# Causal attention computed for two heads at a time in 64-row halves of the array

### What does this kernel compute?

```python
q = (rms_norm(x_q, q_norm_g) @ w_uq).reshape(B, S, 4, 192)
q_nope, q_rope = q[..., :128], q[..., 128:]
q_rope = apply_rope(q_rope, cos[:, :, None, :], sin[:, :, None, :])
kv = (rms_norm(x_kv, kv_norm_g) @ w_ukv).reshape(B, S, 4, 256)
k_nope, v = kv[..., :128], kv[..., 128:]
k_rope = apply_rope(k_rope_raw, cos, sin)      # 64 wide, one for all heads
s = (einsum('bqhd,bkhd->bhqk', q_nope, k_nope)
     + einsum('bqhr,bkr->bhqk', q_rope, k_rope)) * 192 ** -0.5
p = softmax(where(pos_q >= pos_k, s, min), axis=-1)
o = einsum('bhqk,bkhd->bqhd', p, v)
```

### What does the change do?

Attention takes the heads in pairs. A step is one key block for both heads. Rows 0 to 63 of the array work for one head while rows 64 to 127 work for the other: each 128-row product of unrotated scores and of values is made of two 64-row halves, and the heads swap halves for the second ("crossed") one. The query is now rotated itself, so that the rotary part is 64 rows for each head, and both heads' parts lie in the two halves at once. One exponential covers the 1024 columns of both heads; the scores have two slots of two banks instead of four banks. The first two score steps come ahead of the last three projections of the middle stage and are not followed by value matmuls there; the two late query projections are moved out of attention. The last three value steps of a group use all 128 rows. TensorE itself waits for its own halves to have ended ahead of a crossed part. The tables of sine and cosine are made on GpSimd, and the first six chunks of the next group have a bank each.

```diff
+ROPE_LEFT = {9: 5, 10: 10}
 
 CHUNK, SECOND = 0, 1
 MIDDLE = ([(CHUNK, i) for i in range(6, 11)]
           + [(SECOND, 0), (SECOND, 1), (CHUNK, 11), (SECOND, 2), (SECOND, 3), (CHUNK, 12),
-             (SECOND, 4), (SECOND, 5), (CHUNK, 13), (SECOND, 6), (SECOND, 7), (CHUNK, 14),
-             (SECOND, 8), (SECOND, 9), (CHUNK, 15), (SECOND, 10), (CHUNK, 16),
-             (CHUNK, 17), (CHUNK, 18), (SECOND, 11)])
-LATE_BANK = {12: 7, 13: 6}
-RING = (6, 7, 3, 4, 5, 0, 1, 2)
-O_BANK = (3, 6, 7, 2)
-LAST_RING = (4, 5, 0, 1, 6, 7, 3, 2)
-FOLD_BANK = (7, 3, 4, 5)
-Q_BANK, KV_BANK, COL_BANK = 0, 1, 2
+             (SECOND, 4), (SECOND, 5), (CHUNK, 13), (SECOND, 8), (CHUNK, 14), (SECOND, 9), (SECOND, 10),
+             (CHUNK, 15), (SECOND, 11), (CHUNK, 16), (CHUNK, 17), (CHUNK, 18),
+             (SECOND, 12), (SECOND, 13), (SECOND, 6), (SECOND, 7)])
+AHEAD = 23
+EARLY_BANK = (0, 1, 2, 3, 4, 7)
+RING = (4, 5, 6, 0, 1, 2, 3, 7)
...
+        scores = [es.enter_context(nc.psum_tensor(f"ps{i}", [128, 1024], F32)) for i in range(2)]
+        banks = [scores[i // 2][:, i % 2 * 512:i % 2 * 512 + 512] for i in range(4)]
+        banks += [es.enter_context(nc.psum_tensor(f"pb{i}", [128, 512], F32))[:] for i in range(4, 8)]
...
+            def tables(n):
+
+                gp.wait_ge(d_pos, 16 * (n + 1))
+                if n == 0:
+                    gp.wait_ge(d_consts, 48)
+                else:
+                    gp.wait_ge(v_rope, NQ * n)
+                for k, (tab, whole) in enumerate(((tab_cos, tab_sin), (tab_sin, scrX))):
+                    done = 8 * n + 4 * k
+                    if k:
+                        gp.wait_ge(g_tab, done)
+                    gp.tensor_scalar(out=tab[:], in0=posi, scalar1=cols[:, 0:1], scalar2=cols[:, 1 + k:2 + k],
+                                     op0=ALU.mult, op1=ALU.add).then_inc(g_tab, 1)
+                    gp.wait_ge(g_tab, done + 1)
+                    gp.tensor_scalar(out=whole[:], in0=tab[:], scalar1=TO_WHOLE, scalar2=None, op0=ALU.add).then_inc(g_tab, 1)
+                    gp.wait_ge(g_tab, done + 2)
+                    gp.tensor_scalar(out=whole[:], in0=whole[:], scalar1=TO_WHOLE, scalar2=None, op0=ALU.subtract).then_inc(g_tab, 1)
+                    gp.wait_ge(g_tab, done + 3)
+                    gp.tensor_tensor(out=tab[:], in0=tab[:], in1=whole[:], op=ALU.subtract).then_inc(g_tab, 1)
+
+            def masks(n, pair):
+
+                for d in range(3):
+                    t = pair * nst_of(n) + 4 * (n % NTG) + d
+                    gp.wait_ge(a_exp, STEP0[n] + t + 1)
+                    heads = pT[:, t % 4, :].rearrange("p (h b q) -> p h b q", h=2, b=4)
+                    if d == 1:
+                        blocks = heads[:, :, 0:2, :]
+                        gp.affine_select(out=blocks, in_=blocks, pattern=[[0, 2], [0, 2], [1, 128]], compare_op=ALU.is_ge, fill=0.0,
+                                         base=0, channel_multiplier=-1).then_inc(g_mask, 1)
+                    else:
+                        blocks = heads[:, :, d, :]
+                        gp.affine_select(out=blocks, in_=blocks, pattern=[[0, 2], [1, 128]], compare_op=ALU.is_ge, fill=0.0, base=0,
+                                         channel_multiplier=-1).then_inc(g_mask, 1)
+
             for n in range(NG):
 
                 if n + 1 < NG:
@@ -315,24 +373,20 @@
                                      in_=x_tr[n + 1, :, 4 * half:4 * half + 4, :]).then_inc(d_x[(n + 1) % 2], 16)
...
-            def weighted_values(n, h, i):
+            def score_halves(n, t, crossed):
+
+                pair, i = t // nst_of(n), t % nst_of(n)
+                low, high = (2 * pair + 1, 2 * pair) if crossed else (2 * pair, 2 * pair + 1)
+                slot = scores[t % 2]
+                rest = steps_of(n)[i]
+                for k, (kb, q0, at, width) in enumerate(rest):
+                    for h, rows in ((low, slice(0, 64)), (high, slice(64, 128))):
+                        c = h % 2 * 512 + at
+                        m = pe.matmul(slot[:, c:c + width], lhsT=Kn[rows, h, kb * 128:(kb + 1) * 128], rhs=qn[rows, h, q0:q0 + width],
+                                      start=(not crossed and k == 0), stop=crossed, skip_group_check=True)
+                if not crossed:
+                    for kb, q0, at, width in rest:
+                        for h, rows in ((low, slice(0, 64)), (high, slice(64, 128))):
+                            c = h % 2 * 512 + at
+                            m = pe.matmul(slot[:, c:c + width], lhsT=kdup[rows, kb * 128:(kb + 1) * 128], rhs=qr[rows, pair, q0:q0 + width],
+                                          start=False, stop=False, skip_group_check=True)
+                return m
+
...
-                    else:
-                        pe.wait_ge(v_on, 8 * n + 2 * (h - 2) + 2)
-                for kb, q0, at, width in steps_of(n)[i]:
-                    for ql in range(q0 // 128, (q0 + width) // 128):
-                        pb = 4 + 2 * (h % 2) + ql // 2
-                        g0 = (ql % 2) * 129
-                        c = at + 128 * ql - q0
-                        m = pe.matmul(banks[pb][:, g0:g0 + 129], lhsT=pT[:, step % 4, c:c + 128],
-                                      rhs=Vaug[:, kb, h, :], start=(i == 0 and ql % 2 == 0), stop=(d == (0, 1, 2, 2)[ql]),
+                    pe.wait_ge(a_exp, STEP0[n] + t + 1)
+                if t == 0:
+                    pe.wait_ge(v_second, NB * n + NB)
+                    pe.wait_ge(a_val, 4 * n + 4)
+                    if n == 0:
+                        pe.wait_ge(g_ones, 1)
+                elif i == 0:
+                    pe.wait_ge(v_on, 8 * n + 2)
+
...
+            def value_halves(n, t, crossed):
+
+                pair, i = t // nst_of(n), t % nst_of(n)
+                low, high = (2 * pair + 1, 2 * pair) if crossed else (2 * pair, 2 * pair + 1)
+                seen = [False, False]
+                for kb, ql, c in blocks_of(n, t):
+                    if i == 0 and pair == 1 and not crossed and ql == 2:
+                        pe.wait_ge(v_on, 8 * n + 4)
+                    first = i == 0 and not crossed and not seen[ql // 2]
+                    seen[ql // 2] = True
+                    g0 = ql % 2 * 129
+                    for h, rows in ((low, slice(0, 64)), (high, slice(64, 128))):
+                        m = pe.matmul(banks[4 + 2 * (ql // 2) + h % 2][:, g0:g0 + 129], lhsT=pT[rows, t % 4, h % 2 * 512 + c:h % 2 * 512 + c + 128],
+                                      rhs=Vaug[rows, kb, h, :], start=first, stop=crossed and i - 4 * (n % NTG) == (0, 1, 2, 2)[ql],
+                                      skip_group_check=True)
+                return m
+
...
+                    if j == AHEAD:
+                        pe.wait_ge(v_second, NB * n + Q_LEFT[11])
+                        pe.wait_ge(v_kr, 4 * n + 4)
+                        pe.wait_ge(a_chunk, NA * n + act_no(16) + 1)
+                        score_halves(n, 0, False).then_inc(p_half, 1)
+                        pe.wait_ge(a_chunk, NA * n + act_no(18) + 1)
+                        score_halves(n, 1, False).then_inc(p_half, 1)
+                        pe.wait_ge(p_half, STEP0[n] + 1)
+                        score_halves(n, 0, True).then_inc(p_score, 1)
+                        pe.wait_ge(p_half, STEP0[n] + 2)
+                        score_halves(n, 1, True).then_inc(p_score, 1)
                     bank_left(n, j)
                     if kind == CHUNK:
                         chunk(n, i, RING[j % 8])
@@ -482,184 +600,174 @@
...
                 nst = nst_of(n)
-                for s in range(4 * nst + 3):
-                    if s < 4 * nst:
-                        h, i = s // nst, s % nst
-                        bank = s % 4
-                        if s == 0:
-
-                            pe.wait_ge(v_second, NB * n + Q_LEFT[9])
-                            pe.wait_ge(a_chunk, NA * n + act_no(17) + 1)
-                        elif s == 2:
-                            pe.wait_ge(a_chunk, NA * n + act_no(18) + 1)
-                        elif s >= 4:
-                            pe.wait_ge(a_exp, STEP0[n] + s - 3)
-                        if i == 0 and h > 0:
-                            pe.wait_ge(v_second, NB * n + Q_LEFT[10 + h])
-                        for kb, q0, at, width in steps_of(n)[i]:
-                            pe.matmul(banks[bank][:, at:at + width], lhsT=Kn[:, h, kb * 128:(kb + 1) * 128],
-                                      rhs=qn[:, h, q0:q0 + width], start=True, stop=False)
-                            m = pe.matmul(banks[bank][:, at:at + width], lhsT=kdup[:, kb * 128:(kb + 1) * 128],
-                                          rhs=qr[:, h, q0:q0 + width], start=False, stop=True)
-                        m.then_inc(p_score, 1)
-                    if s == 2:
-                        pe.wait_ge(v_second, NB * n + Q_LEFT[8])
-                        second(n, 12, LATE_BANK[12])
```

(157 more changed lines are left out.)

248 lines of the change are left out of this document (107 added, 141 removed).

### What does the profiler show before the change?

One profiled execution on the slowest core, in us unless ns is written; L12 is line 12 of the kernel. 1 busy time (PEld: TensorE's weight loads), 2 busy tenths in 40 slices (PEclk: granted clock), 3 DMA queues, 4 the chain that ended last, 5 costly groups with the idle time before them and its releaser, 6 DMA issues.

```text
span 1334.2 us, 25709 instructions; the slowest of 8 cores (1333.1 to 1334.2 us)
## 1 busy us (share of the span) xinstructions
PE 1284.1 (96%) x7968; PEld 673.3 (50%) x7968; DVE 771.8 (58%) x1429; ACT 786.3 (59%) x1569; POOL 172.3 (13%) x308
## 2 busy tenths in 40 slices
PE   4899999999998999999999999999999899999996
PEld 1544545545544454554644455464564445455463
DVE  0557656373386847457257675727427675654825
ACT  2255665657645475765864556475675456566484
POOL 3011110200203020010011202011010201101002
PEclk9899999999999999999999999999999999999999
DMA  9953323041151404223023231403304232230301
GB/s 163 230 124 80 88 64 104 1 122 46 19 149 26 134 9 103 64 48 119 2 64 104 64 103 34 134 2 79 88 2 104 63 99 68 64 103 1 127 2 64
DMA packets 28498, 102.16 MB, mean 77 GB/s; under 512 B 3536, under 2 KB 3664, under 8 KB 27600
## 3 DMA queue, kind: packets, MB, share of 16 engines
q1 hardware_dynamic: 22320, 77.64, 18.8%
q0 software_dynamic: 6048, 22.87, 10.8%
HBM read 89.82 MB, written 33.55 MB: 92 GB/s over the span
## 4 chain that ended last, share of the span: by engine, by line
PE 93%; DMA 3%; DVE 2%; issue 2%; POOL 0%; DVEq 0%; SPq 0%; POOLq 0%
PE pb L366 38%; PE pb L436 17%; PE pb L461 9%; PE pb L502 9%; PE pb L500 9%; PE pb L396 6%; PE pb L390 2%; PE pb L386 2%; DMA w_in_bf<-w_in 1%; DMA Vaug<-w_ut 1%; PE pb L526 1%; PE pb L357 1%; DVE pws L724 0%; DVE yT L797 0%; DVE rs L841 0%
## 5 line engine op out<-in xcount | busy, mean ns | idle before, releaser
L366 PE MATMUL pb<-xT,w_in_bf 128*128 128x512 bf16 x2432 | 561.8, 381 | 26.9 <-DMA xT<-x_tr 15.7
L366 PEld LDWEIGHTS pb<-xT,w_in_bf 128*128 128x128 bf16 x2432 | 234.8, 98 | 296.3 <-issue 34.0
L633 ACT ACTIVATE pT<-pb 128x512 bf16<-128x512 f32 (+1 forms) x576 | 318.7, 572 | 47.1 <-PE pb L502 21.1
L436 PE MATMUL pb<-w_out_bf,yT 128*128 128x512 bf16 x1024 | 226.5, 379 | 3.6 <-DVE yT L868 3.6
L461 PEld LDWEIGHTS pb<-Vaug,pT 128*128 128x128 bf16 x2176 | 167.7, 98 | 110.0 <-issue 3.6
L500 PE MATMUL pb<-qn,Kn 128*128 128x512 bf16 (+3 forms) x640 | 221.6, 347 | 0.0
L461 PE MATMUL pb<-Vaug,pT 128*128 128x129 bf16 x2176 | 217.9, 221 | 0.0
L502 PE MATMUL pb<-qr,kdup 128*128 128x512 bf16 (+3 forms) x640 | 215.0, 347 | 0.0
L841 DVE RECIPROCAL rs<-pb 128x2 f32<-128x2 f32 x128 | 21.4, 167 | 318.7 <-PE pb L461 317.9
L332 POOL TENSOR_SCALAR_AFFINE_SELECT pT<-pT 128x128 bf16<-128x128 bf16 x128 | 38.3, 299 | 984.4 <-ACT pT L633 984.4
L436 PEld LDWEIGHTS pb<-w_out_bf,yT 128*128 128x128 bf16 x1024 | 98.6, 98 | 120.2 <-issue 4.8
(11 more groups left out here) (98 smaller groups left out, 1163.3 us busy)
## 6 DMA issues: line engine op xcount, KB each, us to landing
xres<-x SPq DMA_DIRECT2D x64, 512.0 KB, 8.6
out<-xres SPq DMA_DIRECT2D x63, 512.0 KB, 2.7
xT<-x_tr POOLq DMA_DIRECT2D x32, 512.0 KB, 8.7
scrX<-positions SPq DMA_DIRECT2D x16, 256.0 KB, 9.4
w_in_bf<-w_in POOLq DMA_DIRECT2D x2, 1024.0 KB, 41.1
w_out_bf<-w_out POOLq DMA_DIRECT2D x1, 2048.0 KB, 69.4
Vaug<-w_ut SPq DMA_DIRECT2D x1, 2048.0 KB, 17.4
Kn<-w_uq SPq DMA_DIRECT2D x1, 1536.0 KB, 34.4
```

The lines of the kernel that those rows point to most:

```text
L366: m = pe.matmul(banks[bank][:], lhsT=w_in_bf[:, ORDER[i], kc, :], rhs=xT[:, n % 2, kc, :], start=(kc == 0), stop=(kc == 7))
L436: m = pe.matmul(banks[out_bank(n, k)][:], lhsT=yT[:, c, tt * 128:(tt + 1) * 128], rhs=w_out_bf[:, c, half * 512:(half + 1) * 512], start=( ...
L633: act.activation(out=pT[:, step % 4, c0:TG], in_=banks[s % 4][:, c0:TG], func=AF.Exp, scale=SCALE).then_inc(a_exp, 1)
```

### How fast was the old version?

| what | value |
|---|---|
| time, median of 3 runs | 1336.58 us (1336.54 to 1336.73) |
| span of the profiled execution, slowest core | 1334.2 us |
| spans of the 8 cores | 1333.1 to 1334.2 us |
| TensorE busy | 1284.1 us (96%) |
| ScalarE busy | 786.3 us (59%) |
| VectorE busy | 771.8 us (58%) |
| GpSimd busy | 172.3 us (13%) |
| TensorE's share of the chain that ended last | 93% |
| mean granted clock of that core | 0.994 |

### What happened to the run time?

Slower: a run takes 1.5% more time than it did.

The changed kernel takes 1356.24 us (median of 4 runs, 1355.72 to 1356.37). It is slower: the ratio to the kernel before is 1.0147, with a 95% interval of 1.0132 to 1.0162, some 20 us.

What follows compares the result with a forecast made beforehand. TensorE was taken to bound the kernel, its matmuls running without a gap through attention. Savings of 38 + 10 - 10 us, with a little lost on later starts, gave about 32 us, so 1304 us, range 1278 to 1346.

Steps and rivals of the forecast that it cites:

- two 64-row halves side by side cost one full matmul: Attention on TensorE: unrotated scores and values keep their cost, rotary part of both heads falls from 0.43 to 0.215 us.
- the bare stream: TensorE's full step for two heads, without waits: 1.09 us, against 1.31 us in the kernel before.
- 58 us less work: TensorE in attention: 48 us over 224 full pair steps and about 10 us on 64 narrower diagonal ones.
- The price of the longer exponential: ScalarE in attention: one exponential of 1024 columns should take 0.6 + 2 x 0.21 = 1.02 us.
- 1.14 us for a full step: Attention's full pair steps: 1.14 us taken instead of 1.09 because of waits, 38 us saved.
- Near lockstep: ScalarE and TensorE in attention: two score slots and TensorE's self-waits tie them together, so 1.14 us a full step.
- TensorE's wait for its own halves: Attention steps: halves end 0.17 us after the next matmul could start (0.38 against 0.215).
- no fixed cost of a group beyond the change of row height: Per group: the array changes row height four times; emptying each time costs 64 x 0.17, about 10 us.
- The diagonal steps: Attention's 64 narrower steps at the diagonal: about 10 us saved.
- The way to the other side that was named: Values in attention: halves don't overlap at 129 columns, adding 0.44 us a step, about 1410 us; slower overall had chance 0.22.
- work moved to GpSimd stays off the chain: Work moved to GpSimd: claimed to stay off the chain, with no separate cost in us given.
- later starts: Later starts: a little lost, within the sum of about 32 us saved.

Runs made afterwards that it cites:

- run 27: Not a run's label: in "they run 27 us over their columns' rate", run is a verb; the steps at the diagonal and after the switch lost 27.2 us in the changed kernel.

### Why was the prediction wrong?

The forecast was a kernel 32 us faster; it became 20 us slower (1356.2 against 1336.6 us).

**The main cause** of the outcome is waiting that the new order of attention makes. Counted against the rate of its own columns, TensorE lost 20 us in attention before and 97 us after, 77 us more, which is more than the 58 us of work that the change saves. With the swap of halves and its waits and half of each exponential left out, and the first pair's evacuation cut to 16 of 128 columns, the kernel took 1301.8 us (one run), 54 us less, at the same number of TensorE instructions.

**Right: two 64-row halves side by side cost one full matmul.** Pairs of 512-column halves start 0.215 us apart, and eight value halves of 129 columns take 0.227 us. With both waits left out a full step of two heads takes 1.10 us (1.09 was forecast for the bare stream).

**Right: 58 us less work.** By columns attention needs 291 us and not 349. The price of the longer exponential was right too: 1.02 us for 1024 columns.

**Wrong: 1.14 us for a full step.** The forecast saved 0.17 us in each full step (one key block for two heads), 38 us in all. This is the first step of the sum that was mis-sized. A group with 4 key blocks more takes 10.04 us longer, which is 1.26 us for each of its 8 further steps; before it was 10.53 us, 1.32 us for two heads. So a full step saves 0.06 us. Over the 192 full steps off the diagonal this is some 21 of the 52 us between forecast and result. "Near lockstep" was the right picture, but the loop through two slots (the PSUM buffers that the scores take in turn) was not added up: scores 1.15 us from their first start to the last end (with 0.1 us of self-wait inside), 0.15 until the exponential starts, 1.02 for it, 0.15 until the slot is written again, 2.47 us for two steps. The hand-overs of 0.15 us were left out. They were also left out of TensorE's wait for its own halves, which was priced by the end of the matmul alone; the wait is released 0.16 us after that end. The two waits also hide each other: taking the swap and the self-waits out alone brought 17.4 us, halving the exponential alone 5.9 us, both together 42 us. An estimate that takes one away and keeps the other finds little.

**Wrong: no fixed cost of a group beyond the change of row height.** The sum held only 10 us for that, and most of the rest of the miss, some 30 us, lies here. The gap at a change of row height is about 0.1 us (a chunk's last matmul is followed by a 64-row one after 0.31 and not 0.22 us), so 64 changes cost about 6 us. The Trainium skill, "TensorEngine Tiling (Array Packing)", Tiling Modes, says that switching the mode drains TensorE; the trace agrees, as the gap shows. But three terms were missing. The diagonal steps, forecast to save 10 us, have narrow scores, so that the same waits are covered by less work: together with the steps after a pair switch they run 27 us over their columns' rate, and 7 us with the swap, its waits and half of each exponential left out. The pair switch (the second pair of heads follows the first), where four value banks must be read by VectorE before the next pair's values, costs 16 us; a smaller evacuation gave back 10.6 us of the total. The first three score steps of a group have waits with no value work between them, 16 us. Taken together, the part of a group that doesn't grow with its key blocks went from 63.4 us (73.9 - 10.5) to 66.1 us (76.1 - 10.0), although the diagonal steps have some 1.1 us less to do in it.

**The way to the other side that was named did not happen.** Halves that don't overlap at 129 columns would have shown as a full step of 1.5 us; it is 1.26, and 1.10 without the waits. The kernel became slower by another way, waits between parts that do overlap.

**The early scores were not a term of the sum**, and they are a gain of the change. It issues the first two score steps of a group ahead of the last three projections; with them put back behind the projections, and nothing else changed, the ratio to the kernel before rose from 1.015 to 1.041, as TensorE then idles 2.04 us at the start of each attention and the granted clock falls to 0.50 after 10 of these 16 gaps (on one core).

**Right: work moved to GpSimd stays off the chain.** It is busy 391 and not 172 us, and has less than 1% of the chain that ended last.

What stays open: why the first matmul starts some 3 us later (the sum held 6 us for later starts, without a reason); whether more slots for scores alone would free the steps, as only shorter exponentials were tried; and how much of the 10 us that remain at the pair switches a different assignment of banks would return, which wasn't tried.

### What carries over to other kernels?

Packing two short products into one array removes work at the full forecast rate, but when the packed parts must take turns in one bank, each turn can cost the engine a wait for its own earlier matmuls (0.1 us a step here), and fewer, larger buffers lengthen the loop through the other engine. Before such a change, add up the loop of one buffer (write, hand-over, read, hand-over, write) beside the engine's own stream, and list what happens at each boundary between heads; the longer of the two sets the step. Waits that hide each other must be taken away together before their cost is seen.

### What did the runs show of the hardware?

- An engine that waits for another starts about 0.15 us after the other's end: ScalarE after TensorE (886.59 to 886.74), TensorE after ScalarE (887.76 to 887.91), TensorE after VectorE (817.20 to 817.35), and also TensorE after itself (886.04 to 886.20). The ends of TensorE's matmuls are modelled ones.
- After TensorE had idled 2.04 us at the start of attention (early scores put back), the granted clock was 0.50, 1.2 of 2.4 GHz, in a stretch that followed, in 10 of the 16 groups of one core. It also fell to 0.50 at shorter gaps: with the swap and its waits left out, TensorE idled 1.27 us, ran four matmuls and idled 0.82 us in three of the shortest groups, and the clock fell each time. In the changed kernel the gaps there are 0.68 to 0.75 and 0.82 us, and it fell in the first of its four shortest groups and not in the other three. At the pair switches of its longer groups, where it starts four matmuls in 1.1 us, the clock stayed at 1.00.
- With the two waits left out, eight 64-row matmuls of 129 columns, each with a weight load of its own, start 0.028 us apart (0.227 / 8), near the 0.025 us between matmuls of one column in the kernel before.
- A load of ScalarE's function table took 1.28 us. The Trainium skill, "ScalarE: Activation LUTs", What ACT_TABLE_LOAD costs, has about 1283 ns for the load itself; the trace agrees.
